# A hybrid decoder layer: the first main tile's projections beside the sample's attention, casts issued ahead, table visits spread, two scans in the down stage

### What is the reference?

```python
z = einsum('bsd,de->bse', x, w_in) + b_in            # D 1024 -> 1792
xr, gate, q, k, v = split(z)                         # 512, 512, 512, 128, 128
xc = causal_conv(concat(conv_hist, xr), conv_w, conv_b)     # width 4
r, i = sigmoid(xc @ w_a + b_a), sigmoid(xc @ w_x + b_x)     # blocks of 64
log_a = -8 * r * softplus(-lru_lambda); a = exp(log_a)
u = sqrt(-expm1(2 * log_a)) * (i * xc)
h_t = a_t * h_(t-1) + u_t                            # the scan, along the sequence
y_lru = gelu(gate) * h
y_attn = softmax_with_sinks(rope(q) @ rope(k).T, window 128) @ v   # 8 heads, 2 kv heads
mixed = concat(rms_norm(y_lru, g_lru), rms_norm(y_attn, g_attn))
h1 = layer_norm(ALPHA * x + mixed @ w_out + b_out, ln1_g, ln1_b)
ffn = (silu(h1 @ w_gate) * (h1 @ w_up)) @ w_down     # 1024 -> 2816 -> 1024
h2 = layer_norm(ALPHA * h1 + ffn, ln2_g, ln2_b)
# prompt: 4 x 8192 rows; sample: 128 x 4 rows, with cached keys, values, conv and scan states
```

### Which lines change?

The first main tile's projections start at step 26 instead of 41 and its attention at 42 instead of 57. For that the sample's queries and keys get a place of their own (`qT_s`, `kT_s`), the sample's new values lie with the cached ones, and the tile's projections use PSUM banks 0 to 3. The sample's rope table has its own tile, and the first main tile's table is loaded near the start; the vector of biases and norm weights is loaded in two parts. GpSimd issues six gate/up casts before its first wait, and the rest before the first tile's residual adds. The copies of the caches to the outputs go into later tiles. In `mix`, steps are renumbered: table functions of ScalarE are farther apart, two scans move from steps 21 and 22 to 24 and 25, and the second norm's root, multiplies and adds come earlier. In the attention, both key/value heads of one block go together and their division comes ahead of the next masks. The first four down loads are issued at gate/up step 20 instead of 17.

```diff
-Q_M0 = 41
-Q_M0ATT = 57
-NSIDE = 72
+Q_M0 = 26
+Q_M0ATT = 42
+NSIDE = 55
 ATT_AT = 22
 ATT_END = ATT_AT + 9
 JOIN = -1
 
 
-P_CONV, M_CONV = (JOIN, JOIN, 2, 9), (0, 1, 12, 14)
-P_CAST, M_CAST = (JOIN, JOIN, 3, 10), (1, 2, 13, 15)
-P_GATE, M_GATE = (1, 2, 5, 11), (3, 4, 15, 16)
-P_EXP, M_EXP = (2, 2, 11, 11), (4, 4, 16, 16)
-P_NEG, M_NEG = (3, 3, 13, 13), (5, 5, 17, 17)
-P_ROOT, M_ROOT = (6, 6, 14, 14), (6, 6, 18, 18)
-P_SCAN, M_SCAN = (7, 8, 15, 16), (10, 11, 21, 22)
-MIXL = (12, 13, 22, 23)
-SQ_ADD = (24, 25, 26)
+P_CONV, M_CONV = (JOIN, JOIN, 2, 9), (0, 1, 17, 18)
+P_CAST, M_CAST = (JOIN, JOIN, 4, 10), (3, 5, 18, 19)
+P_GATE, M_GATE = (2, 3, 10, 12), (6, 8, 20, 21)
+P_EXP, M_EXP = (4, 4, 13, 13), (9, 9, 22, 22)
+P_NEG, M_NEG = (5, 5, 14, 14), (10, 10, 22, 22)
+P_ROOT, M_ROOT = (7, 7, 15, 15), (11, 11, 23, 23)
+P_SCAN, M_SCAN = (8, 8, 16, 16), (12, 13, 24, 25)
+MIXL = (14, 16, 25, 26)
+SQ_ADD = (20, 27, 28)
 SUMS = ATT_AT + 8
-LN2_STAT = (3, 4, 6, 6)
-LN2_ROOT = 14
-LN2_MUL = (15, 17, 18, 18)
-LN2_ADD = (19, 19, 20, 20)
-Y_STORE = (20, 20, 21, 21)
+LN2_STAT = (3, 4, 5, 6)
+LN2_ROOT = 7
+LN2_MUL = (7, 7, 11, 14)
+LN2_ADD = (10, 11, 15, 17)
+Y_STORE = (14, 15, 19, 21)
 X_LOAD = (7, 8, 9, 10)
-DN_AHEAD = 17
+DN_AHEAD = 20
...
+    qT_s = mixT[:, 0:4, 64:64 + NS]
+    kT_s = mixT[:, 4, 64:64 + NS]
...
-        return 4 if T == SMP else 6 if T == M0 else 4 + 2 * (s % 2)
+        return 4 if T == SMP else 2 * (s % 2) if T == M0 else 4 + 2 * (s % 2)
...
-        return 5 if T == T0 or is_pfx(T) else 6 if T == SMP else 7 if T == M0 else 5 + 2 * (s % 2)
+        return 5 if T == T0 or is_pfx(T) else 6 if T == SMP else 1 + 2 * (s % 2) if T == M0 else 5 + 2 * (s % 2)
...
                 if k == Q_M0 + 4 * s:
-                    if s:
-                        pe.wait_ge(*q_a[M0, s - 1, "KTC"])
+                    if s < 2:
+                        pe.wait_ge(*l_a[M0, 2 * s + 1, "GE"])
                     else:
-                        pe.wait_ge(*xt_lane(M0)[M0])
-                        for j in range(2):
-                            pe.wait_ge(*a_v[SMP, 0, j, "SCL"])
+                        pe.wait_ge(*q_a[M0, s - 2, "KTC"])
+                        pe.wait_ge(*q_v[M0, s - 2, "BV"])
                     qkv_proj(M0, s, True)
                 if k == Q_M0 + 4 * s + 2:
                     qk_transposes(M0, s, True)
             i = k - Q_M0ATT
-            for it in (2 * i - 4, 2 * i - 3):
-                if 0 <= it < 16:
-                    att_pv(M0, it)
-            for it in (2 * i, 2 * i + 1):
-                if 0 <= it < 16:
-                    att_qk(M0, it)
+            if 0 <= i - 2 < 8:
+                att_pv(M0, i - 2)
+            if 0 <= i < 8:
+                att_qk(M0, i)
...
-        def att_qk(n, it):
-            s, j, ib = it // 4, it // 2 % 2, it % 2
-            if it >= 2:
-                pe.wait_ge(*a_a[n, it - 2, "EXP"])
+        def att_qk(n, i):
+
+            s, ib = i // 2, i % 2
+            if i:
+                pe.wait_ge(*a_a[n, 2 * i - 1, "EXP"])
             elif n == M0:
                 pe.wait_ge(*q_a[n, 3, "KTC"])
-                pe.wait_ge(*o_a[SMP, 0, "HTC"])
-                pe.wait_ge(*o_v[SMP, 0, 1, "H"])
+                pe.wait_ge(*a_v[SMP, 0, 1, "SCL"])
             else:
                 pe.wait_ge(*l_a[n, 3, "TI"])
-            kt = kT[64 * j:64 * j + 64, (s + ib) * 128:(s + ib + 1) * 128]
-            pe.matmul(ps[4 + it % 2][:, :].rearrange("p (c q) -> p c q", q=128), kt, qT[64 * j:64 * j + 64, :, s * 128:(s + 1) * 128],
-                      start=True, stop=True).then_inc(*a_p.tick(n, it, "QK"))
-
-        def att_pv(n, it):
-            s, j, ib = it // 4, it // 2 % 2, it % 2
-            ob = ps[7 - j]
-            if ib == 0:
-                if s:
+            for j in range(2):
+                kt = kT[64 * j:64 * j + 64, (s + ib) * 128:(s + ib + 1) * 128]
+                m = pe.matmul(ps[4 + j][:, :].rearrange("p (c q) -> p c q", q=128), kt,
+                              qT[64 * j:64 * j + 64, :, s * 128:(s + 1) * 128], start=True, stop=True)
+                m.then_inc(*a_p.tick(n, 2 * i + j, "QK"))
+
+        def att_pv(n, i):
+            s, ib = i // 2, i % 2
+            for j in range(2):
+                it = 2 * i + j
+                if ib == 0 and s:
                     pe.wait_ge(*a_v[n, s - 1, j, "SCL"])
-            pe.wait_ge(*a_v[n, it, "MSK"])
-            for g in range(4):
-                m = pe.matmul(ob[:, g * 65:(g + 1) * 65], pT[:, it % 4, g * 128:(g + 1) * 128], vaug[:, s + ib, j, :],
-                              start=ib == 0 and g == 0, stop=ib == 1 and g == 3)
-            m.then_inc(*a_p.tick(n, it, "PV"))
+                pe.wait_ge(*a_v[n, it, "MSK"])
+                for g in range(4):
+                    m = pe.matmul(ps[7 - j][:, g * 65:(g + 1) * 65], pT[:, it % 4, g * 128:(g + 1) * 128], vaug[:, s + ib, j, :],
+                                  start=ib == 0 and g == 0, stop=ib == 1 and g == 3)
+                m.then_inc(*a_p.tick(n, it, "PV"))
...
+            if 0 <= i - 3 < 8:
+                att_end(M0, i - 3)
             for it in (2 * i - 2, 2 * i - 1):
                 if 0 <= it < 16:
                     att_mask(M0, it)
             if 0 <= i - 3 < 8:
-                att_end(M0, i - 3)
+                att_square(M0, i - 3)
...
+        def att_end(n, i):
+
+            if i % 2:
+                for j in range(2):
+                    ve.wait_ge(*a_p[n, 2 * i + j, "PV"])
+                    attn_div(n, i // 2, j, ps[7 - j])
+
+        def att_square(n, i):
+            if i % 2:
+                attn_sq(n, i // 2)
...
+            if ATT_AT < k <= ATT_AT + 8:
+                att_end(n, k - ATT_AT - 1)
             if ATT_AT <= k < ATT_AT + 8:
                 for it in (2 * (k - ATT_AT), 2 * (k - ATT_AT) + 1):
                     att_mask(n, it)
             if ATT_AT < k <= ATT_AT + 8:
-                att_end(n, k - ATT_AT - 1)
+                att_square(n, k - ATT_AT - 1)
...
-        gu_cast(0)
-        po.wait_ge(*c_vrow.all())
+        for i in range(2):
+            po.dma_start(out=w_out_sb[:, 4 * i:4 * i + 4, :],
+                         in_=w_out[i * 512:(i + 1) * 512, :].rearrange("(k p) n -> p k n", p=128)).then_inc(*c_wout.tick(i))
+        for i in range(6):
+            gu_cast(i)
+        po.wait_ge(*c_norm.all())
         po.tensor_scalar(vrow[:, OFF_BOUT:OFF_BOUT + 1024], vrow[:, OFF_BOUT:OFF_BOUT + 1024], 1.0 / ALPHA, None,
                          ALU.mult).then_inc(*o_g.tick("bout"))
         po.wait_ge(*o_g["bout"])
         residual(SMP)
-        for i in range(2):
-            po.dma_start(out=w_out_sb[:, 4 * i:4 * i + 4, :],
-                         in_=w_out[i * 512:(i + 1) * 512, :].rearrange("(k p) n -> p k n", p=128)).then_inc(*c_wout.tick(i))
-        for i in range(1, 6):
+        for i in range(6, 8):
             gu_cast(i)
+        for i in range(4):
+            dn_cast(i)
         residual(M0)
         xT_load(PX + M0 + 1)
         xT_load(M0 + 1)
-        gu_cast(6)
-        gu_cast(7)
-        for i in range(4):
-            dn_cast(i)
...
-            sp.wait_ge(*q_v[SMP if n == M0 else n - 1, 0 if n == M0 else 3, "COS"])
+            if n > M0:
+                sp.wait_ge(*q_v[n - 1, 3, "COS"])
             sp.dma_start(out=rope_sb[:], in_=ropem_d[n - M0]).then_inc(*d_rope.tick(n))
...
         sp.wait_ge(*c_wxr[1].all())
         sp.dma_start(out=stt_in[0:48, 0:512], in_=sconv).then_inc(*d_st.tick("conv"))
         sp.dma_start(out=stt_in[0:16, 512:1024], in_=slru).then_inc(*d_st.tick("lru"))
+        rope_load(M0)
+        sp.dma_start(out=rope_s[0:NS, :], in_=ropes_d).then_inc(*c_rope_s.tick())
+        sp.dma_start(out=vrow[:, 0:OFF_BOUT], in_=vrow_d[0, 0:OFF_BOUT].partition_broadcast(128)).then_inc(*c_vrow.tick())
         sp.dma_start(out=xh[0:NS, 1, 0, :], in_=xs).then_inc(*d_xs.tick(SMP))
-        sp.wait_ge(*xt_lane(M0)[M0])
-        sp.dma_start(out=vrow[:], in_=vrow_d[0].partition_broadcast(128)).then_inc(*c_vrow.tick())
-        sp.dma_start(out=rope_sb[:, 4, :], in_=ropex_d).then_inc(*d_rope.tick(T0))
-        sp.wait_ge(*d_rope[T0])
-        sp.dma_start(out=rope_sb[0:NS, 0, :], in_=ropes_d).then_inc(*d_rope.tick(SMP))
+        sp.wait_ge(*q_p[T0, 3, "KV"])
+        sp.dma_start(out=vrow[:, OFF_BOUT:NV], in_=vrow_d[0, OFF_BOUT:NV].partition_broadcast(128)).then_inc(*c_norm.tick())
         for s in range(4):
             x_load(M0, s)
...
-        sp.dma_start(out=ks[:, 0:124, :], in_=ck[:, 4:128, :]).then_inc(*d_out.tick("ksc"))
-        sp.dma_start(out=vs[:, 0:124, :], in_=cv[:, 4:128, :]).then_inc(*d_out.tick("vsc"))
         for T in range(M0, TEND):
             n = T + 1
             if is_last(T):
@@ -1954,6 +1969,10 @@
                 gu_load(T, f)
                 if f == 8 and n + 1 < TEND:
                     rope_load(n + 1)
+                if f == 6 and T == M0 + 1:
```

(80 more changed lines are left out.)

2 lines of the change are left out of this document (removed).

### What did one profiled run look like?

One profiled execution on the slowest core, in us unless ns is written; L12 is line 12 of the kernel. 1 busy time (PEld: TensorE's weight loads), 2 busy tenths in 40 slices (PEclk: granted clock), 3 DMA queues, 4 the chain that ended last, 5 costly groups with the idle time before them and its releaser, 6 DMA issues.

```text
span 1842.3 us, 27435 instructions; the slowest of 8 cores (1828.1 to 1842.3 us)
## 1 busy us (share of the span) xinstructions
PE 1555.7 (84%) x8233; PEld 713.7 (39%) x8233; DVE 1218.3 (66%) x2281; ACT 850.5 (46%) x1454; POOL 118.5 (6%) x81
## 2 busy tenths in 40 slices
PE   5652585889987999989998998899998989897996
PEld 2331243334533344434443453344443444343532
DVE  2851575466878586876787687767786778764325
ACT  3840335561476237731775157624772277412200
POOL 2300100002000200020000200020002000010000
PEclk9755688999999999999999999999998999998998
DMA  9995499436235442545144623544245514531555
GB/s 170 166 127 71 97 119 118 152 116 156 51 123 161 140 98 63 172 166 120 38 137 160 159 40 123 159 149 81 87 148 169 117 47 126 185 116 62 160 166 189
DMA packets 95111, 230.40 MB, mean 125 GB/s; under 512 B 16020, under 2 KB 35604, under 8 KB 94232
## 3 DMA queue, kind: packets, MB, share of 16 engines
q1 hardware_dynamic: 66440, 186.98, 32.3%
q0 software_dynamic: 28528, 41.67, 18.3%
HBM read 252.51 MB, written 37.10 MB: 157 GB/s over the span
## 4 chain that ended last, share of the span: by engine, by line
PE 57%; DVE 14%; issue 9%; ACT 8%; DMA 7%; another core or an unknown queue 2%; DVEq 1%; SPq 0%; ACTq 0%; POOL 0%; POOLq 0%
PE ps L755 13%; PE ps L717 9%; PE ps L732 8%; PE ps L421 7%; PE ps L798 6%; DMA wgu<-wgu_b 5%; PE ps L467 3%; DVE xh L1248 2%; DVE lt L1248 2%; PE ps L471 2%; DVE hidT L1613 2%; PE ps L780 2%; PE ps L653 1%; DVE pg_sb L1647 1%
## 5 line engine op out<-in xcount | busy, mean ns | idle before, releaser
L717 PE MATMUL ps<-h1T,wgu 128*128 128x512 bf16 x1408 | 354.6, 393 | 72.7 <-DMA wgu<-wgu_b 67.1
L732 PE MATMUL ps<-h1T,wgu 128*128 128x512 bf16 x1408 | 342.6, 384 | 0.0
L755 PE MATMUL ps<-wdn,hidT 128*128 128x512 bf16 x1232 | 287.2, 384 | 24.4 <-DVE xh L1248 21.3
L1613 DVE TENSOR_TENSOR hidT<-hs_sb,ps 128x512 bf16<-128x512 f32 x176 | 120.4, 684 | 217.3 <-PE ps L732 103.5
L717 PEld LDWEIGHTS ps<-h1T,wgu 128*128 128x128 bf16 x1408 | 139.6, 100 | 253.0 <-issue 106.6
L732 PEld LDWEIGHTS ps<-h1T,wgu 128*128 128x128 bf16 x1408 | 139.8, 99 | 170.5 <-issue 12.2
L1115 ACT ACTIVATE hs_sb<-ps 128x512 f32<-128x512 f32 x176 | 103.8, 597 | 203.8 <-PE ps L717 138.7
L755 PEld LDWEIGHTS ps<-wdn,hidT 128*128 128x128 bf16 x1232 | 115.4, 99 | 162.6 <-issue 42.6
L1248 DVE SCALAR_TENSOR_TENSOR xh<-xh,st,vrow_sb 128x1024 f32<-128x1024 f32 (+1 forms) x132 | 168.8, 1283 | 7.5 <-DVE st L1599 0.5
L421 PE MATMUL ps<-hidT,w_in_sb 128*128 128x512 bf16 x736 | 166.7, 383 | 1.3 <-ACT mix_sb L920 1.1
L1817 POOL TENSOR_TENSOR xh<-xh,vrow_sb 128x1024 f32<-128x1024 f32 (+1 forms) x33 | 83.2, 2534 | 1285.9 <-DMA xh<-xmain 1285.7
(11 more groups left out here) (271 smaller groups left out, 2096.3 us busy)
## 6 DMA issues: line engine op xcount, KB each, us to landing
wgu<-wgu_b SPq DMA_DIRECT2D x176, 512.0 KB, 3.8
wdn<-wdn_b SPq DMA_DIRECT2D x198, 256.0 KB, 2.9
xh<-xmain SPq DMA_DIRECT2D x32, 512.0 KB, 5.9
yp<-xh SPq DMA_DIRECT2D x32, 512.0 KB, 4.2
wgu_b<-w_gu POOLq DMA_DIRECT2D x6, 1536.0 KB, 76.9
hidT<-xmainT POOLq DMA_DIRECT2D x8, 1024.0 KB, 23.1
hidT<-xpreT POOLq DMA_DIRECT2D x7, 1024.0 KB, 18.1
vrow_sb<-vrow SPq DMA_DIRECT2D x1, 3204.0 KB, 19.7
```

The lines of the kernel that those rows point to most:

```text
L717: m = pe.matmul(bG[:, :], wgu[:, sl, 0, k, :], h1T[:, k, :], start=k == 0, stop=k == 7)
L732: m = pe.matmul(bU[:, :], wgu[:, sl, 1, k, :], h1T[:, k, :], start=k == 0, stop=k == 7)
L755: m = pe.matmul(ps[s][:, :], hidT[:, f, s * 128:(s + 1) * 128], wdn[:, i % 4, f2, :], start=f == 0, stop=f == NF - 1)
L1613: ve.tensor_tensor(hidT[:, f, :], sg[:, f % 2, :], ps[(2 * f + 1) % 4][:, :], ALU.mult).then_inc(*f_v.tick(T, f, "HD"))
```

### How fast was the old version?

| what | value |
|---|---|
| time, median of 3 runs | 1847.43 us |
| the profiled execution: its time, its span on core 1 | 1843.83 us, 1842.3 us |
| spans of the 8 cores | 1828.1 to 1842.3 us |
| mean granted TensorE clock | 0.924 to 0.931 |
| TensorE busy | 1555.7 us (84%) |
| VectorE busy | 1218.3 us (66%) |
| ScalarE busy | 850.5 us (46%) |
| GpSimd busy | 118.5 us (6%) |
| DMA moved | 230.40 MB, mean 125 GB/s |

### What was predicted before the run?

The prediction took TensorE, busy for 84% of the span, to bound the kernel. It summed 50 us for the start and 36 us for the steady tiles to 86 us: 1847 - 86 = 1761 us, given as 1762, range 1725 to 1812 us.

### Did it help?

Faster: a run takes 3.4% less time than it did.

The changed kernel took 1783.67 us (median of 4 runs, 1781.66 to 1786.04). Its ratio to the kernel before is 0.9663, with a 95% interval of 0.9639 to 0.9686: 62 us of 1847 us less. Some executions show a die at a lower clock and take up to 2008 us; the comparisons leave them out, two of the four of one experiment among them, which so has no interval.

A forecast was written before the change was run, and what follows sets the result against it.

The forecast's parts named there:

- both limits, the computation and the casts, move by about as much, so I take 50 us: Start, before the first gate/up stage: filling idle DMA time (39 us) and TensorE's waits was taken to gain 50 us.
- The casts' limit: Start: weight casts hold the first gate/up products; 39 us of idle DMA from 172 to 215 us could be filled.
- The computation's limit: Start: TensorE's 29.0 us rope-table wait and half-idle 172 to 215 us; claimed to move about as much as the casts.
- 6 us a tile, 36 us: Six full steady tiles: later down loads, spread second-norm work and two moved scans remove 6 of 15.0 us TensorE waits each.
- The forecast's way to a slower kernel: Down stage: masks delayed 4 us a tile, start gives only 25 us: about 1846 us; chances 0.14 within 2%, 0.03 slower.
- the likeliest case: Whole kernel: predicted time of 1762 us, with chance 0.83 of being faster by over 2%.

### Why was the prediction right in direction and its gain too large?

**The main cause.** The kernel is 62 us (3.4%) faster, mainly because the gate/up stages of tiles 2 to 7 are 13 us shorter: 80.9 us instead of 94.0. The new step tables do that: put alone into the kernel before they gave the ratio 0.9741, or 48 us, with that same 80.9 us stage. In the traces of the kernel before and the changed one, six stages at 13.1 us, and 0.8 us each on the way to the down stage, are 83 us; six down stages, each 6.0 us longer, give back 36 us, which leaves 47 us. The start makes most of the rest: the second gate/up stage begins 14 us sooner (at 490.6 instead of 504.9 us), and from the eighth on 3 us more are gained. With the tables alone the down stage was 58.3 us, and the same sum gives 38 us, so their share lies between 38 and 48 us.

Of the 13.9 us that a gate/up stage with its way gained, some 9 us are waits of TensorE (11.9 against 2.6 us in the tiles read). Most of the rest is its clock: the same matmuls took 85.1 us at a granted clock of 0.96 in the kernel before, and 81.4 us at 1.00 with the tables alone.

**No part of the tables does it.** The gate/up stage with the way to the down stage (median of the cores, mean of tiles 2 to 7), and the waits of TensorE in one such stage:

| kernel | stage, us | waits, us |
|---|---|---|
| before | 97.8 | 11.9 |
| before, row stores behind the last weight load | 93.8 | 10.1 |
| before, the same and the down loads at step 20 | 93.8 | 10.1 |
| before, second norm early | 98.5 | 14.4 |
| before, second norm early, down loads at step 20 | 94.8 | 11.9 |
| changed, second norm back at its old steps | 96.2 | 12.0 |
| before, all tables | 83.9 | 2.0 |
| changed | 83.9 | 2.6 |

The waits are the sums of the rows of one tile each. With any part left out they stay at 10 to 14 us, for the most part under another name. Two groups hold the stage. One is the ordered SyncE queue: a weight load stands behind a row store that waits for the second norm (9.1 us at the longest), or behind a down load that waits for a scan (5.4 us, 7.2 us once the norm was moved). The other is the placement of VectorE's and ScalarE's work: the gates' PSUM held TensorE for 5 to 7 us with the recurrence at its old steps, and the last products came 3.7 to 4.4 us late with the norm at the end. Putting the norm and the row stores back in the changed kernel took the whole gain away (1.0017); the norm and the stores early alone gave none (1.0010). So no single step does it: with the norm and the stores early and the down loads at step 20 weights held TensorE for 0.9 us only, and the stage was still 94.8 us while the recurrence kept its old steps; with the recurrence at its new steps and the norm at its old ones it was 96.2 us. The norm and its stores were put back together, so it is not shown which of the two the changed kernel needs, and how much each moved step of the recurrence is worth was not tried.

**The start: "both limits, the computation and the casts, move by about as much, so I take 50 us" is the step that failed.** The forecast took 50 us for filling the idle DMA time and for the early load of the first tile's rope table. The casts' limit did move: the first gate/up stage has no wait for weights any more and takes 78.6 instead of 112.2 us. The computation's limit moved the other way: that stage begins at 306.7 instead of 290.1 us. The 29.0 us wait for the rope table became a 59.1 us wait for the second tile's transposed load, which GpSimd issues behind the residual adds. With that load issued ahead of the last casts and the adds, the changed kernel's first gate/up stage began at 282.9 us and the ratio was 0.9485. Together the two moves are worth 14 us: the first gate/up stage ends at 385.3 instead of 401.4 us, and the second begins at 490.6 instead of 504.9 us. The changed kernel less the tables gives 14 us too by the ratios (0.9741 less 0.9663, of 1847 us) and 29 us by the last gate/up stage's begin in two traces that were not taken side by side (1641.4 and 1612.0 us), both with the attention's new order in them. By each of these figures the 50 us was the oversized term. The new start was not run without the tables.

**The steady tiles: 6 us a tile, 36 us, was the undersized term.** The forecast took 6 of the 15.0 us that TensorE waited in one steady tile, for gate/up weights, for the gates' PSUM and for the down accumulators, in each of six tiles. They gained 47 us. The waits that it named were the right ones, but it took less than half of them, put nothing down for the clock, which was at 1.00 in a gate/up stage (0.96 before), and its sum held no loss; measured were 13.9 us gained and 6.0 us given back a tile. The forecast's way to a slower kernel, the moved scans delaying the attention's masks by 4 us a tile, came true at 6 us, since the scans run beside GpSimd's residual adds: with the loads of the next tile's rows issued seven steps later the down stage fell from 56.7 to 50.4 us, a scan from 3.04 to 1.28 us, and the kernel to 1748.87 us, ratio 0.9425.

**The two errors together.** The forecast was 86 us, 50 for the start and 36 for the tiles; measured are 14 and 47 us, and 3 us behind the last of these tiles. The time of 1783.67 us lies inside the range of 1725 to 1812 us and 22 us above the likeliest case: the start was taken 36 us too large, the rest 14 us too small. That they cancel in part is luck.

**The slowing beside the adds.** Three operations of VectorE with two inputs in SBUF went from 0.69 to 2.88 us, from 1.28 to 3.04 us and from 0.69 to 2.48 us beside GpSimd's adds of `xh` and `vrow_sb`. Each grew by 1.8 to 2.2 us, less than one add (2.34 to 2.6 us). The Trainium skill, "SBUF — State Buffer", section "Who interferes with whom", says that a VectorE instruction with two SBUF inputs contends with a GpSimd instruction that reads SBUF, and that the issue order decides which of them blocks. The trace agrees: each of the three began after an add had begun.

### What carries over to other kernels?

When a stage's waits have several holders, read all of them before you move one: with one holder moved here the total wait stayed at 10 to 14 us, with all of them moved it was 2 to 3. In an ordered DMA queue, put no entry that waits for another engine's late work in front of a weight load; two stores of a tile moved behind the load were worth 26 us of 1858. When an engine's work moves into another stage, look at what GpSimd does there, and when loads are issued earlier on a queue, look at what stands behind the first wait of the engine that issues them.

### What did the runs show of the hardware?

A 128x512 f32 scan on VectorE took 1.28 us, and 3.04 us while GpSimd added 128x1024 f32 rows; moving the adds away was worth 6.3 us a down stage, and the granted clock of a down stage rose from 0.94 to 1.00 with it. In the kernel before, the adds fell on the attention's masks, and two bf16 mask products of 128x512 took 4.72 us, against 0.75 us for two without an add, and TensorE then waited 2.9 us for the down accumulators that VectorE had to empty behind them. Whether the adds made that wait was not tried.

Plain loads landed late beside the casts that GpSimd had issued. The first tile's four row loads of 512 KB were issued at 91.6 to 93.8 us and landed 84.5 to 161.5 us later, with the DMA share at 0.95 to 1.01; the median of all such loads in the kernel is 4.9 us. The DMA line of the changed kernel for the first four (us to landing, minimum, median, maximum):

```profile
DMA to landing us min/median/max: 84.5/125.3/161.5
```

With the second tile's transposed loads issued between the casts, the last of the same row loads was in by 183 us. Why they came so much sooner then stays open.
